# Prologue modulation: three feature steps as fp32 matvecs on TensorE, the others in two pieces on VectorE

## The diff under test

- `w_ada` for `sh1`, `sc1` comes in three pieces of 3, 3 and 2 feature steps, 8, 8 and 4 panels, with the latent panels placed between them.
- Piece 0 leaves VectorE: for each of the eight row blocks TensorE takes the raw fp32 weights as stationary operand and `cond` broadcast to 128 columns as moving operand, six products for each block, accumulated in two PSUM banks. The other pieces stay on VectorE, with one accumulator where there were two that took turns.
- `c` is loaded with the identity, and `silu` reads its transpose straight from PSUM. `x` is loaded ahead of `b_ada` and `g_mix`. The copy of the transposed `x` moves from ScalarE to VectorE.
- VectorE multiplies all eight steps of `x` by 1/rms before any gain is known; ScalarE makes `h_hi` from that with scale and bias in one operation, VectorE makes the sum (`h_sum`) and then `h_lo`.
- The two `keep_awake` pairs between the latent panels are dropped.

```diff
 EARLY = 2
+PIECES = ((0, 3), (3, 6), (6, 8))
+MOD_N = (8, 8, 4)
+LAT_PANELS = ((8,), (3, 6), (1, 3))
 FILL_AT = {0: 3, 1: 4, 2: 5, 3: 6, 4: 7, 5: 8, 6: 9}
-ADA_FIRST, ADA_LAST = 2 * KC, 5 * KC
-ADA_JOB = [range(ADA_FIRST + 3 * c // 2, ADA_FIRST + 3 * (c + 1) // 2) for c in range(16)]
+ADA_FIRST, ADA_LAST = sum(MOD_N), 5 * KC
+ADA = ADA_FIRST + 4 * KC
+ADA_JOB = [range(2 * KC + 3 * c // 2, 2 * KC + 3 * (c + 1) // 2) for c in range(16)]
 LAG = 2
...
-PIECES = ((0, 2), (2, 4), (4, 6), (6, 7), (7, 8))
-AHEAD_OF = ((), (0, 1), (2, 3), (4, 5), (6,), (7,))
...
-    def ada_piece(q):
+    def ada_piece(q, n):
 
         a, b = PIECES[q]
         w = (b - a) * P
-        kn = PW // (2 * w)
-        for k in range(0, KC, kn):
-            directs.append((len(splits) - 1, [(0, kn, 2 * w, at_, w, cols(I["w_ada"], g * D + a * P, w, k, kn))
-                                              for at_, g in ((0, 1), (w, 0))]))
-            mod_panels.append((q, k, kn, 2 * w))
-            mod_count.append(mod_count[-1] + kn)
-
-    for q in range(len(PIECES) + 1):
-        for k in AHEAD_OF[q]:
+        kn = KC // MOD_N[q]
+        directs.append((len(splits) - 1, [(0, kn, 2 * w, at_, w, cols(I["w_ada"], g * D + a * P, w, n * kn, kn))
+                                          for at_, g in ((0, 1), (w, 0))]))
+        mod_panels.append((q, n * kn, kn, 2 * w))
+        mod_count.append(mod_count[-1] + kn * (q > 0))
+
+    def lat_panels(k0, k1):
+        for k in range(k0, k1):
             panel("lat%d" % k, [(0, 1, D, 0, D, cols(w_in, C_CQ, D, k, 1))])
-        if q < len(PIECES):
-            ada_piece(q)
+
+    done = 0
+    for q in range(len(PIECES)):
+        for n in range(MOD_N[q]):
+            ada_piece(q, n)
+            if n + 1 in LAT_PANELS[q]:
+                lat_panels(done, done + 1)
+                done += 1
+    lat_panels(done, KC)
     assert len(mod_panels)
...
+        GAIN0, SHIFT0 = ps[4][:, 0:3 * P], ps[5][:, 0:3 * P]
+        GAIN, SHIFT = ps[6][:, 0:KC + P], ps[6][:, KC + P:2 * (KC + P)]
...
+                        sp.wait_ge(*((first_used, order[o] + 1) if order[o] < MOD_N[0] else
...
-            for name in ("in_id", "in_va", "in_x"):
+            for name in ("in_id", "in_x", "in_va"):
                 for dst, src in loads[name]:
                     act.dma_start(dst, src).then_inc(s(name), 16)
 
-            act.wait_ge(s("va_t"), 1)
-            line(A(va[:, :], ps[5][:, 0:VA_ROWS], ACT.Copy), "va_ready")
+            act.wait_ge(s("const_ready"), 1)
+            line(A(warm, eps_c, ACT.Silu))
+            act.wait_ge(s("rows_t"), 1)
+            line(A(cond[:, :], ps[6][:, 0:KC], ACT.Silu), "cond_ready")
             line.settle()
-            line(A(cond[:, :], va[:, 56:64], ACT.Silu), "cond_ready")
+            line(A(warm, eps_c, ACT.Sqrt))
 
             arrived(act, "in_x")
             for t in range(TT):
                 line(A(sq[:, 4 * t:4 * t + 4, :].rearrange("p a b -> p (a b)"), x_tm[:, t, :], ACT.Square,
                        accum_out=small[:, 68 + t:69 + t]))
-            act.wait_ge(s("const_ready"), 1)
             line.settle()
             line(A(rms, small[:, 68:70], ACT.Sqrt, scale=1.0 / D, bias=eps_c), "rms_ready")
-            for b in range(4):
-                act.wait_ge(s("x_t"), b + 1)
-                line(A(xT[:, 2 * b:2 * b + 2, :].rearrange("p a b -> p (a b)"), ps[b][:, :], ACT.Copy), "x_copied")
+            act.wait_ge(s("rows_t"), 2)
+            line(A(va[:, :], ps[6][:, KC:KC + VA_ROWS], ACT.Copy), "va_ready")
 
             def square
...
-            split.ahead(AHEAD_OF[1][-1] - AHEAD)
-            act.wait_ge(s("frow_mm"), 2)
-            line(A(bias[0:A_HEADS, 0, :], ps[0][0:A_HEADS, 0:FW], ACT.Copy))
-            line(A(bias[0:NSA_HEADS, 1, :], ps[1][0:NSA_HEADS, 0:FW], ACT.Copy), "frow_copied")
-            act.wait_ge(s("vb_t"), 1)
-            line(A(vb[:, :], ps[2][:, 0:VB_ROWS], ACT.Copy), "vb_ready")
+            split.ahead(0 - AHEAD)
             for q, (a, b) in enumerate(PIECES):
-                split.ahead(AHEAD_OF[q + 1][-1] - AHEAD)
-                act.wait_ge(s("shift_ready"), q + 1)
+                act.wait_ge(s("gain_ready"), q + 1)
                 for c in range(a, b):
-                    high(0, c, shift=0)
+                    line(A(h_hi[:, c, :], sq[:, c, :], ACT.Identity, scale=gs[:, 0, c:c + 1], bias=mod[:, 0, c:c + 1]),
+                         "h_hi")
+                if q == 0:
+                    split.ahead(2 - AHEAD)
+                    act.wait_ge(s("frow_mm"), 2)
+                    line(A(bias[0:A_HEADS, 0, :], ps[4][0:A_HEADS, 0:FW], ACT.Copy))
+                    line(A(bias[0:NSA_HEADS, 1, :], ps[5][0:NSA_HEADS, 0:FW], ACT.Copy), "frow_copied")
+                    act.wait_ge(s("rows_t"), 3)
+                    line(A(vb[:, :], ps[7][:, 0:VB_ROWS], ACT.Copy), "vb_ready")
+                    split.ahead(3 - AHEAD)
+                elif q == 1:
+                    split.ahead(5 - AHEAD)
+                else:
+                    split.ahead(7 - AHEAD)
...
                 n, (q, k0, kn, w) = direct_of[m], mod_panels[m]
                 dve.wait_ge(raw_in[n % RAW], raw_count[n])
-                if k0 == 0 and q >= 2:
-                    dve.wait_ge(s("mod_mm"), q - 1)
                 for j in range(kn):
                     k = k0 + j
-                    src, dst = raw[:, n % RAW, j * w:(j + 1) * w], mod_acc[:, q % 2, k % 2, 0:w]
-                    if k < 2:
+                    src, dst = raw[:, n % RAW, j * w:(j + 1) * w], mod_acc[:, q - 1, 0:w]
+                    if k == 0:
                         ins = V.tensor_scalar(dst, src, cond[:, k:k + 1], None, mult)
                     else:
-                        dve.wait_ge(mod_step, mod_count[m] + j - 1)
+                        dve.wait_ge(mod_step, mod_count[m] + j)
                         ins = stt(out=dst, in0=src, scalar=cond[:, k:k + 1], in1=dst, op0=mult, op1=add)
                     ins.then_inc(mod_step, 1)
 
             def gain_shift(q):
 
                 a, b = PIECES[q]
-                dve.wait_ge(s("mod_mm"), q + 1)
-                line(V.tensor_tensor(mod[:, 1, a:b], GAIN[q][:, a:b], va[:, KC + a:KC + b], add))
-                line(V.tensor_tensor(mod[:, 0, a:b], SHIFT[q][:, a:b], va[:, a:b], add), "shift_ready")
+                if q == 0:
+                    dve.wait_ge(first_used, KC)
+                else:
+                    dve.wait_ge(s("mod_mm"), q)
+                gain, shift = ((GAIN0[:, 0:3 * P:P], SHIFT0[:, 0:3 * P:P]) if q == 0 else
+                               (GAIN[:, a:b], SHIFT[:, a:b]))
+                line(V.tensor_tensor(mod[:, 1, a:b], gain, va[:, KC + a:KC + b], add))
+                line(V.tensor_tensor(mod[:, 0, a:b], shift, va[:, a:b], add))
                 line.settle()
-                line(stt(out=gs[:, 0, a:b], in0=mod[:, 1, a:b], scalar=1.0, in1=va[:, 48 + a:48 + b], op0=add, op1=mult))
-
-            def scaled(c):
+                line(stt(out=gs[:, 0, a:b], in0=mod[:, 1, a:b], scalar=1.0, in1=va[:, 48 + a:48 + b], op0=add, op1=mult),
+                     "gain_ready")
+
+            def normal(c):
+                line(V.tensor_tensor(sq[:, c, :], xT[:, c, :], NRM, mult))
+
+            def h_piece(q):
+
+                a, b = PIECES[q]
                 line.settle()
-                line(stt(out=sq[:, c, :], in0=xT[:, c, :], scalar=gs[:, 0, c:c + 1], in1=NRM, op0=mult, op1=mult), "h_ready")
-
-            def low0(c):
-                dve.wait_ge(s("h_hi"), c + 1)
-                line.settle()
-                line(stt(out=h_lo[:, c, :], in0=sq[:, c, :], scalar=mod[:, 0, c:c + 1], in1=h_hi[:, c, :].bitcast(f32),
-                         op0=add, op1=sub), "h_lo")
+                for c in range(a, b):
+                    line(V.tensor_scalar(h_sum[:, c, :], sq[:, c, :], gs[:, 0, c:c + 1], mod[:, 0, c:c + 1], mult, add), "h_ready")
+                for c in range(a, b):
+                    dve.wait_ge(s("h_ready"), c + 1)
+                    dve.wait_ge(s("h_hi"), c + 1)
+                    line(V.tensor_tensor(h_lo[:, c, :], h_sum[:, c, :], h_hi[:, c, :].bitcast(f32), sub), "h_lo")
...
+            for b in range(4):
+                dve.wait_ge(s("x_t"), b + 1)
+                line(V.tensor_copy(xT[:, 2 * b:2 * b + 2, :].rearrange("p a b -> p (a b)"), ps[b][:, :]), "x_copied")
+            inverse(0)
+            dve.wait_ge(s("cond_ready"), 1)
+            dve.wait_ge(s("x_copied"), 4)
+            dve.wait_ge(s("inv_ready"), 1)
+            for c in range(KC):
+                normal(c)
             dve.wait_ge(s("va_ready"), 1)
-            dve.wait_ge(s("cond_ready"), 1)
-            def scaled_piece(q):
-
-                gain_shift(q)
-                for c in range(*PIECES[q]):
-                    scaled(c)
-
-            def low_piece(q):
-                for c in range(*PIECES[q]):
-                    low0(c)
-
-            for q, ms in enumerate(mods_of):
```

(157 more changed lines are left out.)

## What the kernel has to compute

```python
cond = jax.nn.silu(c)                                   # c: 1024 numbers
mod = (cond @ w_ada + b_ada)[:, None, :]                # w_ada: 1024 x 6144
sh1, sc1, gt1, sh2, sc2, gt2 = jnp.split(mod, 6, -1)
h = _rmsnorm(x, g_mix) * (1.0 + sc1) + sh1              # (x / rms(x)) * g_mix * (1 + sc1) + sh1
x = x + gt1 * _hybrid_mixer(h, ...)                     # begins with h @ w_in
```

## Baseline

| what | value |
|---|---|
| time, median of 3 runs | 801.86 us (801.17 to 805.5) |
| span of the profiled execution | 804.7 us |
| PE busy | 756.7 us (94%) |
| DVE busy | 556.2 us (69%) |
| ACT busy | 439.4 us (55%) |
| granted TensorE clock, first two slices of 20 us | 0.9, 0.7 of full |
| DMA busy share, first four slices of 20 us | 0.9, 0.9, 0.8, 0.7 |
| share of PE in the chain that ended last | 83% |

### Profiler output for the unedited kernel

One profiled execution on the slowest core, in us unless ns is written; L12 is line 12 of the kernel. 1 busy time (PEld: TensorE's weight loads), 2 busy tenths in 40 slices (PEclk: granted clock), 3 DMA queues, 4 the chain that ended last, 5 costly groups with the idle time before them and its releaser, 6 DMA issues.

```text
span 804.7 us, 14677 instructions
## 1 busy us (share of the span) xinstructions
PE 756.7 (94%) x5312; PEld 690.9 (86%) x5312; DVE 556.2 (69%) x1071; ACT 439.4 (55%) x831; POOL 62.7 (8%) x94
## 2 busy tenths in 40 slices
PE   3699999999999999999999999979899999999997
PEld 2599897899997999999999898767797999999997
DVE  3976449897996866666666856369774877777773
ACT  5337466666645655544554646477655654555552
POOL 7001011000445000000000020000000000000000
PEclk9799999999999999999999999899899999999999
DMA  9987797888895567656667294423153766666531
GB/s 294 333 218 240 190 224 219 275 273 267 256 308 150 149 193 201 189 167 198 182 189 161 55 260 125 119 79 92 41 156 100 212 176 195 180 188 192 170 102 53
DMA packets 186934, 148.24 MB, mean 184 GB/s; under 512 B 13663, under 2 KB 171297, under 8 KB 186873
## 3 DMA queue, kind: packets, MB, share of 16 engines
q1 hardware_dynamic: 183008, 143.61, 60.9%
q10 hardware_dynamic: 2232, 3.03, 2.0%
q0 software_dynamic: 1648, 1.00, 0.5%
HBM read 146.29 MB, written 1.36 MB: 183 GB/s over the span
## 4 chain that ended last, share of the span: by engine, by line
PE 83%; DVE 8%; ACT 5%; issue 2%; DMA 1%; ACTq 0%; POOL 0%; DVEq 0%; POOLq 0%
PE ps L2124 20%; PE ps L1762 14%; PE ps L1763 14%; PE ps L1764 14%; PE ps L2126 10%; DVE w_lo L1132 2%; ACT w_hi L692 1%; DMA arena<-in_x 1%; PE ps L2203 1%; PE ps L2006 1%; PE ps L1828 1%; PE ps L1810 1%; PE ps L2028 1%; PE ps L1993 1%; DVE sq L1273 1%
## 5 line engine op out<-in xcount | busy, mean ns | idle before, releaser
L1132 DVE TENSOR_TENSOR w_lo<-raw,w_hi 128x1024 fp32r<-128x1024 f32 (+3 forms) x223 | 270.8, 1236 | 83.5 <-ACT w_hi L692 82.2
L2124 PE MATMUL ps<-h,w_hi 128*128 128x512 f32 x704 | 255.3, 401 | 3.6 <-DVE h L1674 2.1
L692 ACT ACTIVATE w_hi<-raw 128x1024 fp32r<-128x1024 f32 (+3 forms) x223 | 226.4, 1039 | 23.2 <-PE ps L1764 7.9
L2126 PE MATMUL ps<-h,w_lo 128*128 128x256 f32 x704 | 199.7, 284 | 0.0
L2124 PEld LDWEIGHTS ps<-h,w_hi 128*128 128x128 f32 x704 | 133.3, 189 | 36.3 <-issue 1.8
L1762 PE MATMUL ps<-h,w_hi 128*128 128x256 f32 (+1 forms) x472 | 136.9, 290 | 5.4 <-ACT bias L1030 1.2
L2126 PEld LDWEIGHTS ps<-h,w_lo 128*128 128x128 f32 x704 | 133.4, 190 | 0.0
L1763 PE MATMUL ps<-h,w_hi 128*128 128x256 f32 (+1 forms) x472 | 133.0, 282 | 0.0
L1764 PE MATMUL ps<-h,w_lo 128*128 128x256 f32 (+1 forms) x472 | 132.9, 281 | 0.0
L1762 PE MATMUL ps<-g_hi,w_hi 128*128 128x256 f32 x352 | 98.6, 280 | 0.9 <-DVE g_lo L1464 0.9
L1762 PEld LDWEIGHTS ps<-h,w_hi 128*128 128x128 f32 (+1 forms) x472 | 89.4, 189 | 10.7 <-issue 6.8
(11 more groups left out here) (349 smaller groups left out, 1086.8 us busy)
## 6 DMA issues: line engine op xcount, KB each, us to landing
raw<-in_w_in SPq DMA_DIRECT2D x53, 512.0 KB, 5.1
raw<-in_w_down SPq DMA_DIRECT2D x44, 512.0 KB, 4.3
raw<-in_w_gate_up SPq DMA_DIRECT2D x44, 512.0 KB, 4.0
raw<-in_w_ada SPq DMA_DIRECT2D x32, 512.0 KB, 4.7
raw<-in_w_gate SPq DMA_DIRECT2D x22, 512.0 KB, 3.9
raw<-in_w_up SPq DMA_DIRECT2D x22, 512.0 KB, 4.9
raw<-in_w_ada SPq DMA_DIRECT2D x32, 256.0 KB, 5.8
raw<-in_w_o SPq DMA_DIRECT2D x8, 512.0 KB, 4.9
```

The lines of the kernel that those rows point to most:

```text
L692: A(w_hi[:, m % HL, 0:w], raw[:, n % RAW, 0:w], ACT.Copy).then_inc(hi_done, 1)
L1132: V.tensor_tensor(w_lo[:, m % HL, 0:w], raw[:, n % RAW, 0:w], w_hi[:, m % HL, 0:w].bitcast(f32), sub).then_inc(lo_done, 1)
L2124: T.matmul(bank[:, :], hi, h2[:, k, :, :].rearrange("p a b -> p (a b)"), start=(n == 0), stop=False, skip_group_check=True)
L2126: ins = T.matmul(bank[:, 0:SEQ], lo, h_hi[:, k, :], start=False, stop=(n == KC - 1), skip_group_check=True)
```

## Measured

New time over old: 1.0054, so slower.

| | before | after |
|---|---|---|
| median of 20 runs each | 801.72 us (800.29 to 808.45) | 806.96 us (804.60 to 812.50) |
| ratio of the times | | 1.0054, 95% interval 1.0039 to 1.0069 |
| TensorE's first latent panel | 32.30 us | 28.66 us |
| TensorE's transpose of `kr`, behind the first chunks | 66.37 us | 70.74 us |
| span of the profiled execution | 804.7 us | 803.8 us |

The ratio is 4.3 us of 801.7. The medians themselves lie 5.2 us apart. The transpose of `kr` comes 4.37 us later, about the whole measured difference; behind it the same work follows.

The account below looks back on a forecast made before the run. VectorE was taken to set the prologue's pace, then TensorE's own work. A first panel some 7 us sooner, mostly lost to VectorE's remaining 28 us, left `kr` about 1 to 2.7 us sooner: 800.0 us, range 796.5 to 803.5.

Parts of the forecast that it names:

- the lead: Prologue, TensorE's first latent panel: starts some 7 us sooner, a gain then mostly lost before `kr`.
- `kr` 1 to 2.7 us sooner: End of the prologue, the `kr` chunk on TensorE: starts about 1 to 2.7 us sooner, a shift lasting to the end.
- What follows the lead: From first latent panel to `kr`: VectorE's remaining work, about 28 us, in series with TensorE's sums, mostly uses up the lead.
- the first gain at 22 us: Prologue: first gain ready at 22 us, after `x` is transposed by 15 and normalised by 21 to 22.
- the first panel some 7 us sooner: TensorE's first latent panel: starts some 7 us sooner, after split of panel 0 and three steps of `h` by 25 to 27.
- A block of matvecs: Piece 0 on TensorE: 1.34 us a block, 10.7 in all for eight, mostly while `w_ada` and `x` still land.
- `x` was to be normalised by 21 to 22 us: Prologue on VectorE: copying `x` and multiplying by 1/rms, 0.5 us a step, falls into early waiting time, done by 21 to 22.
- about 28 us of work behind the gain: VectorE behind the lead: accumulations, splits of seven panels at 1.18 us and two more pieces of `h`, about 28 us.
- the last panel near 58 to 59.5 us: TensorE's latent panels: it waits for splits between panels, and the last one ends near 58 to 59.5 us.
- The clock: Matvecs and first interrupted panels at the lower level: gain 6 to 8 us later, lead gone, time about 806 us.
- VectorE's accumulations behind the gain: VectorE's modulation accumulations: 16 of 512 to 768 columns remain, estimated at 14 us after 23.5.
- TensorE would wait between its panels: Latent panels: TensorE waits for VectorE's splits between them; no separate size given.

## Looking back

### Why the prediction was wrong

The prediction was 800.0 us, and 806.96 us was measured.

**The main cause of the outcome.** From its first latent panel to the `kr` chunk TensorE takes 36.55 us in place of 28.49. It idles for 5.85 us in place of 0.19, and its mean granted clock is 0.91 in place of 0.99. These 8.06 us more, less the lead of 3.64 us, are 4.4 us, and the measured difference is 0.54% of 801.7, 4.3 us. The idle time comes from moving VectorE's and the ring's work behind the first gain: before, VectorE accumulated from 9.55 us on as the loads landed; after, it accumulates nothing until 29.11 us, and from then on loads, splits, accumulations, sums and the pieces of `h` wait for one another in turn.

What feeds it was tried by taking parts away. The way from the first gain to the marker, TensorE's transpose of `kr`, took 45.1 us in the changed kernel; it is counted from the gain because that alone moved by up to 1.4 us between executions. With the loads cut by 3.1 MB (and slots freed on landing) it took 44.3 us, with VectorE's accumulations cut from 14.1 to 6.5 us 43.2 us, and with both cuts 40.6 us. By these traces the two are limits at the same points, and no single one of them is the price. They are traces of one execution each; by the time of the whole kernel, 1.0055, 1.0024 and 1.0016 of the kernel before, the three runs are not told apart. With the clock held up besides, the kernel took 0.9969 of it, clear of the changed kernel's 1.0054: loads, accumulations and clock together account for the loss. How it divides among them is open, and so is what this run gained behind `kr`. What is left with both cuts, 32.1 us against 28.5 from first panel to `kr`, holds TensorE's waits of 2.0 and 1.0 us at the hand-overs of the second and third gain, the lower clock during panel 0, and 1.6 us of bias products and a transpose that stood ahead of the first panel before and now lie between panels 1 and 2; that this rest belongs to the cut into three pieces is argued from the trace, since no run changed the pieces.

Two steps of the prediction failed. It had `kr` 1 to 2.7 us sooner, and `kr` came 4.4 us later. Of these 5.4 to 7.1 us, 3.4 lie in the lead and 2.0 to 3.7 in what follows it.

**The lead was over-sized.** The prediction had the first gain at 22 us and the first panel some 7 us sooner. The gain came at 25.66, later than the 23.66 of the kernel before, and the panel 3.64 us sooner. Three terms were off. A block of matvecs was priced at 1.34 us from 16 records in 1.78 us; the first blocks took 2.93 and then 2.13 us (6.40 for three), and only those behind 19 us took 1.42 (2.84 for two). Four of them stand ahead of the transposes of `x` on TensorE, which began at 17.44 us where `x` had been there for 6 us. And `x` was to be normalised by 21 to 22 us, but TensorE did two more blocks ahead of spreading 1/rms at 22.15 us; VectorE normalised from 23.00 to 25.7 us, and the gain came right behind. The lower clock could have been read before: the 16 transposes took 3.43 us before the change, and take 1.91 us at 17.44 us after it. The profile's clock column says 1.00 in both places. Products of constants ahead of the three blocks brought them from 6.40 to 4.18 us, but ended too late to bring the gain forward.

**What follows the lead was under-sized.** The prediction gave VectorE about 28 us of work behind the gain, in series with TensorE's sums. It counted busy time, with TensorE waiting only for splits and ending the last panel near 58 to 59.5 us. VectorE's first accumulation behind the gain began at 29.11 and its last split ended at 60.53 us. Of these 31.4 us 26.7 are busy, about what was forecast; the other 4.75 are waits, which that figure did not hold: 1.22 and 1.39 for latent panels that had not landed, 0.18 and 1.50 for TensorE's sums, 0.46 for ScalarE. The last panel ended at 65.2 us. The ring was missing from the sum altogether: between 15 and 35 us it moved 247 GB/s where it had moved 339, 1.8 MB less. A slot came free only when TensorE's matvecs, which ended at 25.5 us, and then VectorE, from 29.11 us on, had used the panel in it; latent panel 1 was issued at 24.23 and panel 2 at 30.88 us. Before and after:

```profile
15.00:35.00 20.00, 11.13 (x69) 9.54 (x67) 17.56 (x34) 10.16 (x18) 2.08 (x4) 0.74 1.04 339
15.00:35.00 20.00, 16.88 (x128) 16.41 (x128) 14.19 (x29) 3.81 (x6) 1.80 (x4) 0.91 0.78 247
```

**The clock** was named in the prediction as the strongest way to the other side, with 806 us if the matvecs and the first panels ran at the lower level. The time came out there, but not by those steps, so the match is partly luck: they wanted the gain 6 to 8 us later than 22 us and the lead gone, where the gain came 3.7 us later and 3.64 us of lead were left. The lower level was paid in three places (the first matvecs, panel 0 and panel 2), but it wasn't the cause alone. With the clock held up ahead of panels 0 and 2 the way from the first gain to the marker shrank by 0.3 us, as TensorE waited 1.55 us for the split of panel 1 instead; and with loads and accumulations cut holding it up shrank that way by 0.5 us. The Trainium skill, on the page "TensorE: Matmul & The Clock Gate", in the section "HAM oscillation — how this bites in real kernels", says that waits for loads between short bursts of products make each burst start slow. The trace agrees in part: after 3.12 us idle panel 0 began at 0.28 us per product, fell to 0.41 within 1 us and took 4.5 us. By that page the lost clock would be a cost of its own; here the run that kept panel 0 at 0.28 us gained 0.3 us up to `kr`, and that measurement decides.

**Right** were VectorE's accumulations behind the gain, 14.06 us measured against 14 predicted (those of the kernel before take 21.5 us, where the prediction had 23.5), and that TensorE would wait between its panels.

### What to carry to other kernels

An engine that paces a stage is not relieved by moving its first work elsewhere if that work was the part it did while it would have waited for loads: count its idle time ahead of the stage and what it can start on next, not only its busy time. When work is moved in a ring of buffers, ask who frees the slots and when, since a panel that is loaded before its user can start stops all loads behind it. When taking away one cost changes little, take two away together before ruling both out: here 0.8 and 1.9 us became 4.5, read from one trace each. And count a point in a trace from the last event that the edit cannot touch: here that event alone moved by up to 1.4 us from one execution to the next.

### What the runs showed of the hardware

In the first 15.7 us the profile shows a granted clock of 1.00, and yet the same products ran at half speed: 12 records in 2.93 us at 4.89 us against 24 in 2.84 us at 22.70. Durations of like products show the level there, the clock column does not. And the clock can fall while TensorE is already working again: it was idle until 28.66 us, its first five products of panel 0 took 0.28 to 0.35 us, and those from 29.50 us on 0.41.
